# Choosing the experts four tiles at a time inside the output projection, with one tile's logits moved ahead of the last turning

### What does this kernel compute?

```python
mix = jnp.concatenate([y_a, y_b, y_c, y_d], axis=-1) @ w_out
x = layer_norm(DN_ALPHA * x + mix, ln1_g, ln1_b)
x = layer_norm(DN_ALPHA * x + moe_ffn(x, ...), ln2_g, ln2_b)

def route(xf, router_w, router_bias):           # 16 experts in 4 groups of 4
    aff = jax.nn.sigmoid(xf @ router_w)
    biased = aff + router_bias
    gscore = lax.top_k(biased.reshape(n, 4, 4), 2)[0].sum(-1)
    _, gsel = lax.top_k(gscore, 1)              # the best group
    _, eidx = lax.top_k(jnp.where(emask, biased, NEG), 2)   # two experts in it
    w = jnp.take_along_axis(aff, eidx, axis=-1)
    return eidx, w / w.sum(-1, keepdims=True)
```

### What does the change do?

The choice of experts becomes a function `choose(g)` on four tiles. VectorE calls it after its iterations 6, 10 and 14 and once after the loop. ScalarE takes a sigmoid for each group, the last group as tiles 12 to 14 and tile 15. At the end TensorE runs `logits(14)` ahead of `turn_x1(15)`, and ScalarE copies the turned tile 14 ahead of the square root of tile 15. The bias is loaded early, into a place of its own.

```diff
@@ sync engine
             sp.dma_start(rw[:, :, :], a["router_w"]).then_inc(S["rw_in"], 16)
+            sp.dma_start(rbias, ...).then_inc(S["route_in"], 16)
...
-            sp.wait_ge(S["x1_made"], NT)
-            sp.dma_start(rbias, ...).then_inc(S["route_in"], 16)
@@ tensor engine
-                if 1 <= t <= NT:
+                if 1 <= t < NT:
                     turn_x1(t - 1)
                 if t == 2:
                     pe.wait_ge(S["rw_in"], 16)
                 if t >= 2:
                     logits(t - 2)
+                if t == NT:
+                    turn_x1(NT - 1)
-            pe.wait_ge(S["oh_made"], 1)
+            pe.wait_ge(S["oh_made"], NT // 4)
@@ scalar engine
+            def turned_x1(q):
+                act.wait_ge(S["xt_made"], q + 1)
...            # the two copies of the turned tile, as before
+            def logits_out(q):
+                act.wait_ge(S["lg_made"], q + 1)
+                act.activation(lgt[:, q, :], bank[6][:, 0:NE], ACT.Copy).then_inc(S["lg_out"], 1)
+                if q == NT - 2:
+                    act.wait_ge(S["lg_out"], NT - 1)
+                    act.activation(aff[:, NT - 4:NT - 1, :], ..., ACT.Sigmoid).then_inc(S["aff_made"], 1)
+                elif q == NT - 1:
+                    act.wait_ge(S["lg_out"], NT)
+                    act.activation(aff[:, q, :], lgt[:, q, :], ACT.Sigmoid).then_inc(S["aff_made"], 1)
+                elif q % 4 == 3:
+                    act.wait_ge(S["lg_out"], q + 1)
+                    act.activation(aff[:, q - 3:q + 1, :], ..., ACT.Sigmoid).then_inc(S["aff_made"], 1)
             for t in range(NT + 1):
                 if 1 <= t < NT - 1:
                     high_y(t + 1)
+                if t == NT - 1:
+                    turned_x1(t - 1)
                 if t < NT:
                     act.wait_ge(S["sq_in"], t + 1)
                     act.activation(..., ACT.Sqrt, ...).then_inc(S["sq_out"], 1)
-                if t >= 1:
...            # copies of the turned tile t-1
-                if t >= 2:
...            # copy of the logits of tile t-2
-            act.wait_ge(S["lg_made"], NT)
-            act.activation(lgt[:, NT - 1, :], bank[6][:, 0:NE], ACT.Copy).then_inc(S["lg_out"], 1)
-            act.wait_ge(S["lg_out"], NT)
-            act.activation(aff[:, :, :], lgt[:, :, :], ACT.Sigmoid).then_inc(S["aff_made"], 1)
+                if t == NT:
+                    logits_out(t - 2)
+                if t >= 1 and t != NT - 1:
+                    turned_x1(t - 1)
+                if 2 <= t < NT:
+                    logits_out(t - 2)
+            logits_out(NT - 1)
@@ vector engine
+            def choose(g):
+                T = slice(4 * g, 4 * g + 4)
+                ve.wait_ge(S["aff_made"], g + 1 + (g == NT // 4 - 1))
...            # the same 36 instructions up to the choice, and the four for the weights, on [:, T, :]
             for t in range(NT):
...
                 ve.scalar_tensor_tensor(x_, x_, st[:, 15:16], tiled(ln_b), ALU.mult, ALU.add).then_inc(S["x1_made"], 1)
-            ve.wait_ge(S["aff_made"], 1)
-            ve.wait_ge(S["route_in"], 16)
...            # the 36 instructions and the four on all 16 tiles
+                if t >= 6 and t % 4 == 2:
+                    choose(t // 4 - 1)
+
+            choose(NT // 4 - 1)
```

More of the change, by code:

```diff
@@ L339, in hybrid_layer @@
         aff = carve(NT, NE)
+        rbias = carve(NE)
+        weight = carve(2, NT)
         assert top[0] <= ARENA - KD // 2 * D
@@ L349, in hybrid_layer @@
         tb1 = [carve(64) for _ in range(3)]
-        rbias = carve(NE)
         dest_i = carve(2, NT, dtype=I32)
@@ L353, in hybrid_layer @@
         place = [carve(2, NT) for _ in range(2)]
-        weight = carve(2, NT)
         assert top[0] <= ARENA
@@ L497, in _ @@
             sp.dma_start(rw[:, :, :], a["router_w"]).then_inc(S["rw_in"], 16)
+            sp.dma_start(rbias, a["router_bias"][None, :].to_broadcast((P, NE))).then_inc(S["route_in"], 16)
             for t in range(2, NT):
@@ L500, in _ @@
                 row(t)
-            sp.wait_ge(S["x1_made"], NT)
-            sp.dma_start(rbias, a["router_bias"][None, :].to_broadcast((P, NE))).then_inc(S["route_in"], 16)
             sp.wait_ge(S["xt_made"], NT)
@@ L1103, in _ @@
             rows_turned(NT - 1)
+            def turned_x1(q):
+                act.wait_ge(S["xt_made"], q + 1)
+                if q >= 2:
+                    act.wait_ge(S["lg_made"], q - 1)
+                for m in range(2):
+                    act.activation(x1T[q % 2][:, 4 * m:4 * m + 4, :].rearrange("p a b -> p (a b)"), bank[4 + m][:],
+                                   ACT.Copy).then_inc(S["xt_out"], 1)
+            def logits_out(q):
[3 more added lines that the diff above has]
+                    act.wait_ge(S["lg_out"], NT - 1)
+                    act.activation(aff[:, NT - 4:NT - 1, :], lgt[:, NT - 4:NT - 1, :], ACT.Sigmoid).then_inc(S["aff_made"], 1)
+                elif q == NT - 1:
[3 more added lines that the diff above has]
+                    act.wait_ge(S["lg_out"], q + 1)
+                    act.activation(aff[:, q - 3:q + 1, :], lgt[:, q - 3:q + 1, :], ACT.Sigmoid).then_inc(S["aff_made"], 1)
             for t in range(NT + 1):
@@ L1110, in _ @@
                                    bias=chan[:, CH_EPS:CH_EPS + 1]).then_inc(S["sq_out"], 1)
-                if t >= 1:
[L1113 to L1119, removed]
-                if t >= 2:
-                    q = t - 2
-                    act.wait_ge(S["lg_made"], q + 1)
-                    act.activation(lgt[:, q, :], bank[6][:, 0:NE], ACT.Copy).then_inc(S["lg_out"], 1)
-            act.wait_ge(S["lg_made"], NT)
-            act.activation(lgt[:, NT - 1, :], bank[6][:, 0:NE], ACT.Copy).then_inc(S["lg_out"], 1)
-            act.wait_ge(S["lg_out"], NT)
-            act.activation(aff[:, :, :], lgt[:, :, :], ACT.Sigmoid).then_inc(S["aff_made"], 1)
+                if t == NT:
[5 more added lines that the diff above has]
+            logits_out(NT - 1)
             for n in range(4):
@@ L1564, in _, with do, first_max @@
                                  ALU.subtract).then_inc(S["wl_made"], 1)
+            def do(ins):
+                need(step(ins))
+            def choose(g):
+                T = slice(4 * g, 4 * g + 4)
+                ve.wait_ge(S["aff_made"], g + 1 + (g == NT // 4 - 1))
+                if g == 0:
+                    ve.wait_ge(S["route_in"], 16)
+                b16 = lambda x, n: x[:, :, None].to_broadcast((P, 4, n))
+                bia = rt[1]
+                do(ve.tensor_tensor(bia[:, T, :], aff[:, T, :], rbias[:, None, :].to_broadcast((P, 4, NE)), ALU.add))
+                v = bia[:, T, :].rearrange("p t (g k) -> p t g k", k=4)
+                vk = [v[:, :, :, k] for k in range(4)]
+                do(ve.tensor_tensor(r4[0][:, T, :], vk[0], vk[1], ALU.max))
+                do(ve.tensor_tensor(r4[1][:, T, :], vk[0], vk[1], ALU.min))
+                do(ve.tensor_tensor(r4[2][:, T, :], vk[2], vk[3], ALU.max))
+                do(ve.tensor_tensor(r4[3][:, T, :], vk[2], vk[3], ALU.min))
+                do(ve.tensor_tensor(r4[4][:, T, :], r4[0][:, T, :], r4[2][:, T, :], ALU.max))
+                do(ve.tensor_tensor(r4[5][:, T, :], r4[0][:, T, :], r4[2][:, T, :], ALU.min))
+                do(ve.tensor_tensor(r4[6][:, T, :], r4[1][:, T, :], r4[3][:, T, :], ALU.max))
+                do(ve.tensor_tensor(r4[5][:, T, :], r4[5][:, T, :], r4[6][:, T, :], ALU.max))
+                do(ve.tensor_tensor(r4[7][:, T, :], r4[4][:, T, :], r4[5][:, T, :], ALU.add))
+                def first_max(out_, x, order, eq, wgt, m1, m2, n):
+                    do(ve.tensor_reduce(m1[:, :, None], x, AX.X, ALU.max))
+                    do(ve.tensor_tensor(eq, x, b16(m1, n), ALU.is_equal))
+                    do(ve.tensor_tensor(wgt, eq, order[:, None, :].to_broadcast((P, 4, n)), ALU.mult))
+                    do(ve.tensor_reduce(m2[:, :, None], wgt, AX.X, ALU.max))
+                    do(ve.tensor_tensor(out_, wgt, b16(m2, n), ALU.is_equal))
+                first_max(r4[2][:, T, :], r4[7][:, T, :], C(C_GW, 4), r4[0][:, T, :], r4[1][:, T, :], r1[0][:, T], r1[1][:, T], 4)
+                do(ve.tensor_copy(rt[2][:, T, :].rearrange("p t (g k) -> p t g k", k=4),
+                                  r4[2][:, T, :, None].to_broadcast((P, 4, 4, 4))))
+                do(ve.tensor_tensor(rt[3][:, T, :], bia[:, T, :], rt[2][:, T, :], ALU.mult))
+                do(ve.tensor_scalar(rt[4][:, T, :], rt[2][:, T, :], -NEG, NEG, ALU.mult, ALU.add))
+                do(ve.tensor_tensor(rt[5][:, T, :], rt[3][:, T, :], rt[4][:, T, :], ALU.add))
+                for c in range(2):
+                    oh = rt[8 + c][:, T, :]
+                    first_max(oh, rt[5][:, T, :], C(C_EW, NE), rt[6][:, T, :], rt[7][:, T, :], r1[2][:, T], r1[3][:, T], NE)
+                    do(ve.scalar_tensor_tensor(rt[5][:, T, :], oh, 2 * NEG, rt[5][:, T, :], ALU.mult, ALU.add))
```

(7 more changed lines are left out.)

### What does the profiler show before the change?

One profiled execution on the slowest core, in us unless ns is written; L12 is line 12 of the kernel. 1 busy time (PEld: TensorE's weight loads), 2 busy tenths in 40 slices (PEclk: granted clock), 3 DMA queues, 4 the chain that ended last, 5 costly groups with the idle time before them and its releaser, 6 DMA issues.

```text
span 2111.5 us, 30449 instructions
## 1 busy us (share of the span) xinstructions
PE 1890.1 (90%) x10248; PEld 1596.2 (76%) x10249; DVE 1317.1 (62%) x2033; ACT 662.0 (31%) x1353; POOL 613.3 (29%) x460
## 2 busy tenths in 40 slices
PE   6979999989999999998999947987999999999950
PEld 5758888869888888887788846876788888888840
DVE  1887787862667777776644456889854443444018
ACT  2222212213454444445211132322233333333323
POOL 1020202010121212111211103663455555555429
PEclk9999999997999999999999968998999999999975
DMA  6846465541000000001333352787655455554346
GB/s 233 298 162 214 166 221 170 179 159 52 1 1 1 1 1 1 1 1 59 103 111 119 110 199 85 254 321 281 200 184 176 110 179 178 179 179 139 79 114 244
DMA packets 61857, 288.66 MB, mean 137 GB/s; under 512 B 6944, under 2 KB 7072, under 8 KB 55104
## 3 DMA queue, kind: packets, MB, share of 16 engines
q1 hardware_dynamic: 44832, 225.86, 29.3%
q0 software_dynamic: 16928, 61.52, 12.3%
HBM read 223.39 MB, written 63.96 MB: 136 GB/s over the span
## 4 chain that ended last, share of the span: by engine, by line
PE 77%; DVE 13%; DMA 3%; POOL 3%; ACT 2%; issue 1%; SPq 0%; POOLq 0%; DVEq 0%; ACTq 0%
PE bank L841 18%; PE bank L860 9%; PE bank L770 8%; PE bank L716 7%; PE bank L587 5%; PE bank L588 5%; PE bank L593 5%; PE bank L677 5%; PE bank L697 4%; DVE at L1674 4%; POOL at L1860 2%; DVE at L1707 2%; PE bank L827 1%; PE bank L548 1%; PE bank L787 1%; PE bank L629 1%
## 5 line engine op out<-in xcount | busy, mean ns | idle before, releaser
L841 PE MATMUL bank<-at,at 128*128 x1920 | 462.7, 397 | 26.4 <-DVE at L1674 21.7
L841 PEld LDWEIGHTS bank<-at,at 128*128 128x128 f32 x1920 | 364.4, 192 | 103.3 <-issue 27.7
L1707 DVE CAST at<-at 128x1024 fp32r<-128x1024 f32 x176 | 124.0, 765 | 271.3 <-DMA at<-in_w_exp 271.3
L1674 DVE TENSOR_TENSOR at<-at,at 128x1024 fp32r<-128x1024 f32 x192 | 278.5, 1512 | 1.8
L860 PE MATMUL bank<-at,at 128*128 x960 | 226.8, 392 | 5.1 <-POOL at L1821 5.1
L587 PE MATMUL bank<-at,at 128*128 128x512 f32 x512 | 209.5, 409 | 7.6 <-DVE at L1244 7.6
L860 PEld LDWEIGHTS bank<-at,at 128*128 128x128 f32 x960 | 182.0, 190 | 43.4 <-issue 5.4
L716 PE MATMUL bank<-at,at 128*128 128x65 f32 x1648 | 212.3, 272 | 0.0
L1442 DVE COPY at<-bank 128x512 f32<-128x512 f32 (+1 forms) x211 | 142.9, 677 | 108.9 <-PE bank L697 108.9
L716 PEld LDWEIGHTS bank<-at,at 128*128 128x128 f32 x1648 | 205.8, 196 | 0.1
L593 PE MATMUL bank<-at,at 128*128 128x512 f32 x512 | 201.6, 394 | 4.1 <-POOL at L1747 4.1
(11 more groups left out here) (264 smaller groups left out, 2629.6 us busy)
## 6 DMA issues: line engine op xcount, KB each, us to landing
at<-in_w_exp SPq DMA_DIRECT2D x48, 2048.0 KB, 9.7
at<-w_in_parts SPq DMA_DIRECT2D x96, 512.0 KB, 3.3
w_in_parts<-at SPq DMA_DIRECT2D x32, 512.0 KB, 4.6
at<-in_xT SPq DMA_DIRECT2D x8, 1024.0 KB, 6.2
at<-in_w_in SPq DMA_DIRECT2D x32, 256.0 KB, 3.8
at<-in_x SPq DMA_DIRECT2D x16, 512.0 KB, 3.6
x_rows<-at POOLq DMA_DIRECT2D x16, 512.0 KB, 3.8
sum_rows<-at POOLq DMA_DIRECT2D x16, 512.0 KB, 3.8
```

Source lines behind the costliest of these rows:

```text
L841: mm = pe.matmul(ps[:], x_[:, k, :], part(slot, at + k * DE, DE), start=(k == 0 and n == 0), stop=(k == KD - 1 and n == 2))
L1674: ins = ve.tensor_tensor(w_parts[:, s, k:k + D], w_in_slot[s][:, k:k + D], w_parts[:, s, WT_N + k:WT_N + k + D].bitcast(F32), ALU.subtract)
L1707: ins = ve.tensor_copy(w_parts[:, s, WT_N + k:WT_N + k + D], w_in_slot[s][:, k:k + D])
```

### How long did it take before?

| what | value |
|---|---|
| time, median of 3 runs | 2111.04 us (2110.59 to 2114.72) |
| the profiled execution's own time | 2113.32 us |
| its span | 2111.5 us |
| busy share of PE, DVE, ACT, POOL | 90%, 62%, 31%, 29% |
| chain that ended last: PE, DVE, DMA, POOL, ACT | 77%, 13%, 3%, 3%, 2% |
| granted TensorE clock, 1208 to 1224 us | 1.00 |
| the same, 1224 to 1229.7 us | 0.78 |
| the same, 1229.7 to 1239 us | 0.50 |
| PE idle for DVE at L1674 in the expert blocks | 21.7 us in 4 waits, 1426 to 1502 us |

### Faster or slower?

Run time stayed within half a per cent, down by 0.28%.

| | before | with the change |
|---|---|---|
| time, median of 20 runs each | 2116.31 us | 2109.43 us |
| ratio, 95% interval | | 0.9972 [0.9962, 0.9981] |
| the profiled execution's own time | 2113.32 us | 2109.15 us |
| its span | 2111.5 us | 2107.3 us |
| DVE busy, instructions | 1317.1 us, x2033 | 1337.0 us, x2153 |

The ratio is a gain of 0.28%, which on 2113 us is 5.9 us, between 4.0 and 8.0; the two medians differ by 6.9 us, inside that interval. Single runs of one kernel spread over 10 us and more, so a difference of a few microseconds has to be located in the trace and not only in the times.

What follows compares the result with a forecast made beforehand. TensorE was taken as the limit inside the projection, with nothing overlapping behind the last tile. The terms -4.9 - 1.5 + 1.2 + 0.3 gave -4.9 us, so 2106.1 us; predicted 2106 us, range 2101 to 2111.

Steps and rivals of the forecast that it cites:

- The last group: Choice on the last four tiles, behind the loop: estimated 8.7 us instead of 13.6 us for all tiles, saving 4.9 us.
- The sigmoid's table load and the smaller sigmoid: At the end, behind the last logits: the 1.28 us table load comes earlier and the sigmoid is smaller, saving 1.5 us.
- the two middle groups: In the projection loop: about 9.5 us each, with a square root's table reload, stalling 0.6 us each, 1.2 us together.
- The third group: Before the last residual: about 9.5 us falls into 8.10 us of idle time, making the last tile 1.5 us late.
- The logits of tile 14 moved ahead of the last turning: At the projection's end: turning, copy and logits of tile 15 end about 0.3 us later, so moving them gains nothing.
- The later waits of TensorE for the split of the expert weights: Behind the choice: PE's later waits for the weight split were to move with the saving; no separate size given.
- The saving: Behind the last tile, where nothing overlaps: what is saved there should reach the end; the sum was -4.9 us.
- the two other outcomes: Small instructions cost 0.3 us or more: about +5 us, 2116 us; or TensorE keeps full clock: another 4 us go, 2102.

### Why was the prediction right, and which steps of it missed?

The measured gain was 5.9 us (4.0 to 8.0) where 4.9 us was forecast. Below, the stretch is the time from the turning of tile 14, right behind the last `mix`, to the first matmul that counts the choices. The main cause is that only four of the 16 tiles are still to be chosen when the last logits arrive: from the first instruction of the choice to the counting it took 8.61 us instead of 13.63. With one choice on all 16 tiles put back alone, the stretch grew from 23.90 to 27.10 us (30.56 before the change), and the kernel was only 1.7 us faster than before, not distinguishable from no gain.

- The last group was to save 4.9 us, from 22 instructions at 0.26 us and 14 at 0.22. (These make 8.8 us and not the 8.7 that was written, so the saving by them is 4.8.) It saved 5.0 us: the choice took 8.61. The profile shows why the price of small instructions hardly falls: 16 elements a row took 0.18 us (every 0.21 us), 64 took 0.23 us (every 0.26), and 256 took 0.43 us (every 0.46). The Trainium skill, "VectorE: DVE Perf Modes", the section on the TRN2 errata, says that each instruction on SBUF pays a fixed cost, and gives (N + 151) cycles at 0.96 GHz for a float32 tensor_tensor of 512 or 2048 elements; carried down to 16, 64 and 256, that makes estimates of 0.17, 0.22 and 0.42 us, and the trace agrees.
- The sigmoid's table load and the smaller sigmoid were to save 1.5 us. They saved 1.49 us, from 1.97 to 0.48 us. Added alone to the kernel before, the early sigmoid shortened the stretch by 1.48 us.
- Each of the two middle groups was to stall `mix` by 0.6 us, 1.2 us in all. This step missed: there was no stall. The group took 9.2 us and not 9.5, and the square root's table load, counted into the stall, was done while ScalarE was idle, long before the statistics of the next tile (it ran at 1147.60 in one of these tiles, right behind a copy, and the square root at 1157.40). `low_y` ended 0.08 us ahead of the `mix` that needs it, and from the first `mix` to the turning of tile 14 it took 217.9 us before and after. The step was close: with groups of 9.5 us, `low_y` would have come 0.2 us late.
- The third group was to fall into 8.10 us of idle time and make the last tile 1.5 us late. It took 9.2 us and made it 1.07 us late: the residual started 1.27 us after the turning of tile 14, against 0.20.
- The logits of tile 14 moved ahead of the last turning were said to gain nothing. This step missed. The last logits were to end 0.3 us later than before; they ended 0.15 us earlier (14.81 us after the turning of tile 14, against 14.96). With only the order at the end put back (the turning of tile 15 ahead of the logits of tile 14), the stretch was 1.22 us longer and TensorE waited 4.17 us for the last tile. The move does gain, and it pays for the late tile.
- The sum of the stretch is 5.02 + 1.49 + 0.15 = 6.66 us, and both traces of the changed kernel show it (23.90 and 23.86 us against 30.56). The prediction had 4.9 for the stretch and the loop together; the missing 1.8 us are the stalls that did not come (1.2), the logits (0.45) and 0.1 of the choice.
- The later waits of TensorE for the split of the expert weights were to move with the saving. They did, within what the traces resolve: the last of the four ended 209.9 us after the first product of block 0 before the change (1501.50), and 212.2 and 210.5 us after it in two traces with the change (1497.04 and 1493.35).
- The saving does reach the end. In the first trace with the change the span is only 4.2 us shorter, although the start of the stretch was already 1.2 us early, which looks as if 3.7 us were lost behind the choice. A second execution of the same kernel took 37.13 us from the counting to the first product and 820.4 us from there to the end, against 37.09 and 819.9 before. So the loss belongs to that execution and not to the change: over seven traces, of this kernel and its variants, the part behind the first product varied from 819.9 to 826.5 us. The times agree, as 6.7 us lies between 4.0 and 8.0.
- Of the two other outcomes that were named, neither came. Small instructions did not cost 0.3 us, but 0.21 to 0.26 from one start to the next. TensorE did not keep its full clock at the end: its granted clock was 0.50 from 1227.3 to 1237.5 us, and 16 logits matmuls took 3.57 us, against 1.86 in the loop.
- That the absolute time came out near the forecast of 2106 us is in part luck. The forecast took 4.9 us from 2111.04, the median of 3 runs of the kernel before; over 20 runs that median was 2116.31. The same sum would then have given 2111.4, and 2109.43 was measured. The time of the kernel before was set 5.3 us too low and the gain too small (6.9 us lie between the two medians of 20 runs), and the two errors partly cancel.

The groups gain nothing by being small. With the same four groups all behind the loop the stretch took 42.04 us, and the kernel was 0.62% slower than before (0.42% to 0.81%).

What is not settled: the single times of the parts. The early sigmoid alone added to the kernel before (0.9994 of its time) and the changed kernel with the old order at the end (0.9990) can't be told from the kernel before by their times; the effects of these parts are shown in the traces only, one trace each.

### What carries over to other kernels?

When a chain of small dependent vector instructions follows a loop, cut it by the tiles that are ready early and put the pieces under the loop's matmuls, but do not expect a quarter to cost a quarter: one took 8.6 us to the counting here, four in a row 36.4, and the whole 13.6. Only what is hidden is gained. Measure the idle time of the engine against the next thing that the matmuls need, and expect the piece nearest to the end to delay the last tile. A stretch between two fixed instructions of the trace resolves a change of 1 us (it repeated within 0.04 us here), where 10 runs and their median don't. Behind such a stretch one trace is not enough: a second one of the same kernel took away a loss of 3.7 us that the first had seemed to show, all but 0.5 us.

### What did the runs show of the hardware?

- A table load on ScalarE took 1.28 us, and the sigmoid behind it started 0.01 us after it (1239.11 + 1.28 to 1240.40 before the change, 1231.15 + 1.28 to 1232.44 after). The Trainium skill, "ScalarE: Activation LUTs", section "What ACT_TABLE_LOAD costs", gives 1283 ns for the load, and the trace agrees. It adds 1380 ns of drain, 2.66 us for a switch; here the copy ahead of the load ended 0.02 us before it (1231.13 to 1231.15), so no such wait is to be seen, and the measurement decides.
- A shorter pause did not save TensorE's clock. Ahead of the logits of tile 14 it was idle for 1.94 us with the change, and for 0.86 us with one choice on 16 tiles. In the first case those 16 matmuls took 3.57 us, at the lower level throughout; in the second 2.82 us, at a granted clock of 0.66 over 1230.5 to 1233.3, between 1.00 over 1227 to 1230.5 and 0.50 from 1233.3 on, so that the clock fell within them. Before the fall TensorE had run small turnings and logits behind the last full `mix` (1222.7 to 1225.4 with the change). The clock stayed at 0.50 through the last logits, with TensorE busy for 8.95 of the 10.2 us from 1227.3 to 1237.5.
- How soon the clock came back in the 64 position matmuls differed between executions of one kernel: granted 0.67 over 1260 to 1270.7 in the first trace with the change (10.67 us), 0.78 over 1259.2 to 1268.5 in the second (9.32 us). These are the rows of the second, the stretches of the position matmuls and of the first products (length, busy time and count of PE, PEld, DVE, ACT and POOL, granted clock, DMA share, GB/s):

```profile
1259.20:1268.50 9.30, 9.28 (x64) 9.15 (x64) 9.20 (x8) 3.62 (x1) 0.00 (x0) 0.78 0.00 2
1282.90:1290.60 7.70, 7.70 (x26) 6.18 (x27) 7.70 (x8) 0.00 (x0) 1.77 (x2) 0.72 0.23 69
```
